# The order of the projections inside a hybrid layer's mixer

### What is the reference?

```python
def hybrid_layer(h, p_i, ...):
    h = h + 0.5 * swiglu(rmsnorm(h, ffn1_norm), ffn1_w_gate, ffn1_w_up, ffn1_w_down)
    u = rmsnorm(h, mix_norm)
    z = u @ w_in
    m_qk, m_v, m_o, m_i, m_f, a_q, a_k, a_v, g_m, g_a = jnp.split(z, offs, axis=-1)
    ...
    hm = mlstm_chunkwise(mq, mk, mv, ig, lf)            # recurrent branch, 4 heads of 256
    hm = head_rmsnorm(hm, m_out_norm.reshape(M_HEADS, M_HEAD_DIM)).reshape(bsz, t, M_WIDTH)
    hm = (jax.nn.sigmoid(m_o.astype(jnp.float32)) * hm).astype(h.dtype)

    aq = head_rmsnorm(a_q.reshape(bsz, t, A_Q_HEADS, A_HEAD_DIM), a_q_norm).astype(h.dtype)
    ak = head_rmsnorm(a_k.reshape(bsz, t, A_KV_HEADS, A_HEAD_DIM), a_k_norm).astype(h.dtype)
    av = a_v.reshape(bsz, t, A_KV_HEADS, A_HEAD_DIM)
    ha = swa_gqa_sinks(aq, ak, av, a_sinks)             # attention branch, 16 heads of 64

    merged = jax.nn.sigmoid(g_m) * (hm @ w_branch_m) + jax.nn.sigmoid(g_a) * (ha @ w_branch_a)
    h = h + merged @ w_out
    ...
```

### Which lines change?

Four things move, on TensorE, ScalarE and VectorE alike; no operation of the computation is added or dropped.

- The four blocks of `gm` go between the heads: after each of them TensorE does the scores of the next head and the values of this one. ScalarE's sigmoids of `gm` go between its work on the heads, and their result lies in another buffer (`sig_m`).
- `aq` and `ak` go ahead of `hmT` and `bm`.
- The transposes of queries and keys follow `bm`.
- `ga` goes behind them, right ahead of attention.

```diff
--- before.py
+++ after.py
@@ -332,6 +332,7 @@
         sig_o = view(9352, TT, D)
         m_arg, m_s = view(11440, 2, 384), view(12208, 2, 384)
         sig_g, merged = view(3200, TT, D), view(5248, TT, D)
+        sig_m = n_prob_a.rearrange("p a b c -> p (a b c)").rearrange("p (t n) -> p t n", t=TT)
         qn, kn, kT, av = view(7296, TT, D), view(9344, TT, 512), view(1152, AKV, T), view(2176, TT, 256)
         qT = view(10368, KT, T)
         squares = [W[:, 12416:12928], W[:, 2688:3200]]
@@ -806,26 +807,27 @@
                             ins = mm(o[:, 0:MHD + 1], m_s[:, h % 2, lo:lo + P], v_ext[:, n, h, :], n == 0, n == tt)
                         close_unit(("mn", h, tt), ins)
 
-                for h in range(MH + 1):
-                    if h < MH:
-                        mscores(h)
-                    if h:
-                        mvalues(h - 1)
-                tokens_by_features("gm", KT, O_GM, D, range(2), x_op(xh), x_op(xl), "act", wb)
+                def head_step(h):
+                    if h + 1 < MH:
+                        mscores(h + 1)
+                    mvalues(h)
+
+                mscores(0)
+                tokens_by_features("gm", KT, O_GM, D, range(2), x_op(xh), x_op(xl), "act", wb, after=head_step)
+                tokens_by_features("aq", KT, O_AQ, D, range(2), x_op(xh), x_op(xl), "dve", wb)
+                tokens_by_features("ak", KT, O_AK, BANK, range(2), x_op(xh), x_op(xl), "dve", wb)
                 pe.wait_ge(out_of(("mn", MH - 1, 1)), emptied(("mn", MH - 1, 1)))
                 ready = features_of("hmT", U, range(2))
                 tokens_by_features("bm", KT, 0, D, range(2), hid(yh, T), hid(yl, T), "dve",
                                    lambda *k: lblock(a["w_branch_m_2"], *k), ready=ready)
 
-                tokens_by_features("aq", KT, O_AQ, D, range(2), x_op(xh), x_op(xl), "dve", wb)
-                tokens_by_features("ak", KT, O_AK, BANK, range(2), x_op(xh), x_op(xl), "dve", wb)
-                tokens_by_features("ga", KT, O_GA, D, range(2), x_op(xh), x_op(xl), "act", wb)
                 pe.wait_ge(out_of(("aq", 1, 1)), emptied(("aq", 1, 1)))
                 for u in range(4):
                     transposes(("qT", u), "act", [qn[:, tt, kt * P:(kt + 1) * P] for kt in (2 * u, 2 * u + 1) for tt in range(TT)])
                 pe.wait_ge(out_of(("ak", 0, 1)), emptied(("ak", 0, 1)))
                 for u in range(2):
                     transposes(("kT", u), "act", [kn[:, tt, j * P:(j + 1) * P] for j in (2 * u, 2 * u + 1) for tt in range(TT)])
+                tokens_by_features("ga", KT, O_GA, D, range(2), x_op(xh), x_op(xl), "act", wb)
                 pe.wait_ge(out_of(("kT", 1)), emptied(("kT", 1)))
 
                 def ascores(n):
@@ -1184,17 +1186,11 @@
                             act.wait_ge(dve_part.sem, dve_part.next())
                             act_(U[:, tt, (h - 1) * MHD:h * MHD], o[:, 0:MHD], ACT.Square, scale=small[:, 88:89],
                                                accum_out=small[:, 89:90]).then_inc(act_part.sem, act_part.up())
-                for c in range(2):
-                    for tt in range(TT):
-                        act.wait_ge(psum_full.sem, filled(("gm", c, tt)))
-                        act_(sig_g[:, tt, c * BANK:(c + 1) * BANK], bank_of(("gm", c, tt)), ACT.Sigmoid, scale=rms[tt]).then_inc(act_out.sem, act_out.up())
-                for u in range(4):
-                    act.wait_ge(psum_full.sem, filled(("hmT", u)))
-                    o = bank_of(("hmT", u))
-                    for j in range(2):
-                        ins = act_(yh[:, (2 * u + j) * T:(2 * u + j + 1) * T], o[:, j * T:(j + 1) * T],
-                                   scale=vt[:, V_MO + 2 * u + j:V_MO + 2 * u + j + 1])
-                    ins.then_inc(act_part.sem, act_part.up())
+                    if h in (1, 3):
+                        c = h // 2
+                        for tt in range(TT):
+                            act.wait_ge(psum_full.sem, filled(("gm", c, tt)))
+                            act_(sig_m[:, tt, c * BANK:(c + 1) * BANK], bank_of(("gm", c, tt)), ACT.Sigmoid, scale=rms[tt]).then_inc(act_out.sem, act_out.up())
 
                 for name in (("aq", 0), ("aq", 1), ("ak", 0)):
                     for tt in range(TT):
@@ -1207,11 +1203,13 @@
                             act.wait_ge(squares_used.sem, squares_used.next())
                         act_(squares[tt][:, 0:n], o[:, 0:n], ACT.Square, scale=rms[tt]).then_inc(act_part.sem, act_part.up())
                 act.wait_ge(squares_used.sem, squares_used.next(2))
-                act.wait_ge(out_of(("bm", 1, 1)), emptied(("bm", 1, 1)))
-                for c in range(2):
-                    for tt in range(TT):
-                        act.wait_ge(psum_full.sem, filled(("ga", c, tt)))
-                        act_(sig_g[:, tt, c * BANK:(c + 1) * BANK], bank_of(("ga", c, tt)), ACT.Sigmoid, scale=rms[tt]).then_inc(act_out.sem, act_out.up())
+                for u in range(4):
+                    act.wait_ge(psum_full.sem, filled(("hmT", u)))
+                    o = bank_of(("hmT", u))
+                    for j in range(2):
+                        ins = act_(yh[:, (2 * u + j) * T:(2 * u + j + 1) * T], o[:, j * T:(j + 1) * T],
+                                   scale=vt[:, V_MO + 2 * u + j:V_MO + 2 * u + j + 1])
+                    ins.then_inc(act_part.sem, act_part.up())
                 for u in range(4):
                     act.wait_ge(psum_full.sem, filled(("qT", u)))
                     o = bank_of(("qT", u)).rearrange("p (j t) -> p j t", j=2)
@@ -1220,6 +1218,10 @@
                     act.wait_ge(psum_full.sem, filled(("kT", u)))
                     o = bank_of(("kT", u)).rearrange("p (j t) -> p j t", j=2)
                     act_(kT[:, 2 * u:2 * u + 2, :], o, scale=vt[:, V_AK:V_AK + 1]).then_inc(act_out.sem, act_out.up())
+                for c in range(2):
+                    for tt in range(TT):
+                        act.wait_ge(psum_full.sem, filled(("ga", c, tt)))
+                        act_(sig_g[:, tt, c * BANK:(c + 1) * BANK], bank_of(("ga", c, tt)), ACT.Sigmoid, scale=rms[tt]).then_inc(act_out.sem, act_out.up())
                 for n in range(len(a_groups) + LAG):
                     if n < len(a_groups):
                         qt, heads = a_groups[n]
@@ -1739,17 +1741,6 @@
                                                             op0=ALU.mult, op1=ALU.mult).then_inc(dve_out.sem, dve_out.up())
                     if h:
                         mvalues(h - 1)
-                for u in range(4):
-                    low_scaled(("hmT", u), (V_MO + 2 * u, V_MO + 2 * u + 1),
-                               lambda j: yl[:, (2 * u + j) * T:(2 * u + j + 1) * T], lambda j: yh[:, (2 * u + j) * T:(2 * u + j + 1) * T])
-                dve.wait_ge(out_of(("gm", 1, 1)), emptied(("gm", 1, 1)))
-                for c in range(2):
-                    for tt in range(TT):
-                        cols = slice(c * BANK, (c + 1) * BANK)
-                        keep_up(("bm", c, tt))
-                        dve.wait_ge(psum_full.sem, filled(("bm", c, tt)))
-                        v.tensor_tensor(merged[:, tt, cols], bank_of(("bm", c, tt)), sig_g[:, tt, cols], ALU.mult).then_inc(dve_out.sem, dve_out.up())
-
                 for name in (("aq", 0), ("aq", 1), ("ak", 0)):
                     for tt in range(TT):
                         keep_up((*name, tt))
@@ -1773,6 +1764,16 @@
                             v.scalar_tensor_tensor(out=dst[:, :, 0, :], in0=x, scalar=rms[tt], in1=r, op0=ALU.mult, op1=ALU.mult)
                             v.scalar_tensor_tensor(out=dst[:, :, 1, :], in0=x, scalar=rms[tt], in1=r, op0=ALU.mult,
                                                    op1=ALU.mult).then_inc(dve_out.sem, dve_out.up())
+                for u in range(4):
+                    low_scaled(("hmT", u), (V_MO + 2 * u, V_MO + 2 * u + 1),
+                               lambda j: yl[:, (2 * u + j) * T:(2 * u + j + 1) * T], lambda j: yh[:, (2 * u + j) * T:(2 * u + j + 1) * T])
+                dve.wait_ge(out_of(("gm", 1, 1)), emptied(("gm", 1, 1)))
+                for c in range(2):
+                    for tt in range(TT):
+                        cols = slice(c * BANK, (c + 1) * BANK)
+                        keep_up(("bm", c, tt))
+                        dve.wait_ge(psum_full.sem, filled(("bm", c, tt)))
+                        v.tensor_tensor(merged[:, tt, cols], bank_of(("bm", c, tt)), sig_m[:, tt, cols], ALU.mult).then_inc(dve_out.sem, dve_out.up())
                 v.tensor_scalar(small[:, 232:248], sink, float(AHD) ** 0.5, None, ALU.mult).then_inc(dve_own.sem, dve_own.up())
                 dve.wait_ge(dve_own.sem, dve_own.now())
                 for n in range(len(a_groups) + N_LAG):
```

### What does the profiler show before the change?

One profiled execution on the slowest core, in us unless ns is written; L12 is line 12 of the kernel. 1 busy time (PEld: TensorE's weight loads), 2 busy tenths in 40 slices (PEclk: granted clock), 3 DMA queues, 4 the chain that ended last, 5 costly groups with the idle time before them and its releaser, 6 DMA issues.

```text
span 2924.2 us, 34915 instructions
## 1 busy us (share of the span) xinstructions
PE 2752.2 (94%) x13475; PEld 2209.9 (76%) x13475; DVE 1892.6 (65%) x2173; ACT 566.0 (19%) x1224; POOL 125.4 (4%) x118
## 2 busy tenths in 40 slices
PE   5999999799997997899899999999989999999998
PEld 3777776577776764789688877788878887878887
DVE  3455456455437357787776968587677687766766
ACT  2111110311111135212110231311020013131101
POOL 0000000000001002200000001010000000000100
PEclk8999999899998998999999999699999999978999
DMA  6332422344334443455454535155455454433643
GB/s 244 130 110 78 158 101 87 97 135 167 140 107 124 145 123 73 131 188 189 155 175 169 163 129 172 45 184 182 147 192 184 166 168 139 158 102 101 203 160 136
DMA packets 251850, 420.65 MB, mean 144 GB/s; under 512 B 35576, under 2 KB 93376, under 8 KB 251680
## 3 DMA queue, kind: packets, MB, share of 16 engines
q1 hardware_dynamic: 247824, 410.09, 42.9%
q0 software_dynamic: 2720, 5.14, 0.6%
q10 hardware_dynamic: 1136, 3.12, 0.3%
HBM read 417.27 MB, written 1.05 MB: 143 GB/s over the span
## 4 chain that ended last, share of the span: by engine, by line
PE 60%; issue 28%; DVE 5%; DMA 2%; POOL 2%; ACT 1%; SPq 1%; ACTq 0%; POOLq 0%; DVEq 0%
PE psum L406 57%; PE psum L420 2%; POOL small L1872 2%; DVE wgt_lo L1291 1%; SPq L1963 1%; DMA W<-nat_rpb 1%; DVE wgt_hi L1289 1%; DMA raw<-ada_w 1%; ACT psum L916 1%; ACT xh L916 0%; DMA raw<-nat_w_in 0%; DMA raw<-mlp_w 0%; POOL W L1912 0%; PE psum L627 0%; ACT W L916 0%
## 5 line engine op out<-in xcount | busy, mean ns | idle before, releaser
L1291 DVE TENSOR_TENSOR wgt_lo<-raw,wgt_hi 128x2048 fp32r<-128x2048 f32 (+2 forms) x352 | 776.1, 2205 | 12.1
L406 PE MATMUL psum<-wgt_hi,xh 128*128 128x512 f32 (+2 forms) x1824 | 704.3, 386 | 13.3 <-DVE wgt_lo L1291 8.0
L406 PE MATMUL psum<-wgt_lo,xh 128*128 128x512 f32 (+2 forms) x1824 | 695.3, 381 | 0.0
L406 PE MATMUL psum<-wgt_hi,xl 128*128 128x512 f32 (+2 forms) x1824 | 695.2, 381 | 0.0
L1289 DVE CAST wgt_hi<-raw 128x2048 fp32r<-128x2048 f32 (+2 forms) x352 | 415.5, 1180 | 334.2 <-PE psum L406 122.3
L406 PEld LDWEIGHTS psum<-wgt_hi,xh 128*128 128x128 f32 x1824 | 346.9, 190 | 93.1 <-issue 20.2
L406 PEld LDWEIGHTS psum<-wgt_hi,xl 128*128 128x128 f32 x1824 | 346.6, 190 | 66.5
L406 PEld LDWEIGHTS psum<-wgt_lo,xh 128*128 128x128 f32 x1824 | 346.8, 190 | 64.8 <-issue 1.0
L406 PE MATMUL psum<-wgt_hi,yh 128*128 128x512 f32 x944 | 371.8, 394 | 7.5 <-DVE wgt_lo L1291 4.9
L406 PE MATMUL psum<-wgt_hi,yl 128*128 128x512 f32 x944 | 367.8, 390 | 0.0
L406 PE MATMUL psum<-wgt_lo,yh 128*128 128x512 f32 x944 | 367.6, 389 | 0.0
(11 more groups left out here) (172 smaller groups left out, 2059.9 us busy)
## 6 DMA issues: line engine op xcount, KB each, us to landing
raw<-mlp_w SPq DMA_DIRECT2D x64, 1024.0 KB, 5.3
raw<-w_in SPq DMA_DIRECT2D x60, 1024.0 KB, 5.0
raw<-ada_w SPq DMA_DIRECT2D x48, 1024.0 KB, 7.3
raw<-ffn_w_gate SPq DMA_DIRECT2D x40, 1024.0 KB, 5.1
raw<-ffn_w_up SPq DMA_DIRECT2D x40, 1024.0 KB, 5.1
raw<-ffn_w_down SPq DMA_DIRECT2D x40, 1024.0 KB, 5.0
raw<-ret_w_in SPq DMA_DIRECT2D x24, 1024.0 KB, 5.3
raw<-nat_w_in SPq DMA_DIRECT2D x12, 1024.0 KB, 5.3
```

Source lines behind the costliest of these rows:

```text
L406: return pe.matmul(o, l, r, start=start_, stop=stop, skip_group_check=True)
L1291: v.tensor_tensor(wgt_lo[:, s % RING, :size], r, wgt_hi[:, s % RING, :size], ALU.subtract).then_inc(split_done.sem, split_done.up())
```

### How fast was the old version?

| | |
|---|---|
| median of three runs | 2924.24 us (2920.22 to 2925.92) |
| profiled execution: its own time, its span | 2926.24 us, 2924.2 us |
| TensorE (PE) busy | 2752.2 us, 94% |
| VectorE (DVE) busy | 1892.6 us, 65% |
| ScalarE (ACT) busy | 566.0 us, 19% |
| mean granted TensorE clock | 0.954 of full speed |
| mixer of the first layer, heads to the first attention scores | about 1708 to 1842 us of the span |

### Did it help?

Change in run time: +0.36%.

The new order takes 2935.66 us (median of 20 runs, 2930.78 to 2940.31) against 2924.95 us before (20 runs): a ratio of 1.0036, 95% interval 1.0029 to 1.0044, or about 10.7 us more. The profiled execution took 2931.87 us, with a span of 2930.1 us and a mean granted clock of 0.951.

What follows compares the result with a forecast made beforehand. No engine was taken as saturated throughout; VectorE's queue delays the recurrent projection. TensorE idle roughly 14 us against 11 loses 2 to 3 us a layer, about 5 over two: 2929 us, 8 in 10 between 2915 and 2941.

Steps and rivals of the forecast that it cites:

- the sum of VectorE's queue: Ahead of the recurrent projection: four heads (29 us), ten splits (35), six tiles (at most 20), about 84 us plus waits.
- the fillers cover the waits they meet: In the heads and ahead of attention, four moved gate blocks each should cover TensorE's wait, 9 us a layer in all.
- 14 us of idle TensorE in the new order: Three places, mostly ahead of the recurrent projection: VectorE's 84 us plus waits against TensorE's 70 us leaves roughly 14 us idle.
- Two to three us lost a layer: From the heads to attention: the net loss a layer, about 5 us over two layers.
- Its two terms: TensorE's idle time from the heads to attention: roughly 14 us in the new order, 11 us in the old.
- The way to the other side: VectorE's splits fit into waits counted as its work; recurrent projection starts on time, most of 9 us kept: about 2912 us.

### Why was the prediction right on the direction and too low on the size?

The prediction was 2929 us, about 5 us slower (0.16%), and the measured change is 10.7 us (2924.95 to 2935.66, ratio 1.0036, 95% interval 1.0029 to 1.0044). The time lies in its range of 2915 to 2941 us, but that range reaches from 9 us faster to 17 us slower and by itself says little; of its chances, within 0.2% had 0.40 and slower, which came, 0.38.

- **The main cause.** VectorE works its queue in order, and the new order puts the low part of the recurrent output, an operand of the recurrent projection, behind four heads, ten weight splits, four query tiles and two key tiles. In the trace it begins at 1791.5 us, 84.8 us after VectorE's first work of the heads; the prediction had counted 84 us and two or three of waits. TensorE, ready with the transposes at 1782.6, starts the recurrent projection at 1792.45, after 9.8 us of waiting. With 11 us a layer of VectorE's subtraction taken away (seven eighths of it, on the query and key blocks) the new order took 2916.2 us, about 20 us less; the same cut in the old order was worth 5 us. With the recurrent output's transposes, its high part on ScalarE and its low part on VectorE put ahead of the key tiles, the new order took 2923.8 us, 14 us less. The Trainium skill ("TensorE: Matmul & The Clock Gate", Part 1, on queue depths) calls the queues of ScalarE and VectorE strictly first in, first out; the timeline agrees, with the operations in the program's order up to 1791.5.

- **A second queue, which the prediction left out.** The high part of the same operand stood in ScalarE's queue behind a wait for VectorE's work on the key tiles: it began at 1789.53 us, after 7.8 us of waiting, and the low part needs it. So a new place in VectorE's queue alone could have gained at most 2.0 us; ScalarE's order had to move with it. This wait too ends with VectorE's key tiles, so that the sum of VectorE's queue came out right without it.

- **That the fillers cover the waits they meet: right, but the first was worth nothing by itself.** TensorE's 7.0 us of waiting in the heads went to zero, and so did 1.7 us ahead of the attention scores. With the recurrent gate alone put between the heads, and all else in the old order, the wait came back as 10.5 us ahead of the recurrent output's transposes, and the kernel was slower than before by 0.16% (0.06 to 0.26%). VectorE has the same work in both orders (92.1 and 92.5 us busy in the stretch); filling TensorE's gap does not make it end sooner, and splitting the filler's blocks makes the heads end later, 45.9 us after their start instead of 30.0 us. The filler ahead of attention, and the other moves, were not run alone.

- **14 us of idle TensorE in the new order: about right.** The prediction set VectorE's 84 us against 70 us of TensorE's work up to the projection. The trace has 84.8 and 70.6 us in the first layer, 84.8 and 73.1 us in the second. Over the whole stretch from the heads to the first attention scores TensorE was idle for 12.6 to 15.2 us in the two layers of three traces, against 10.6 and 10.7 us before, for which the prediction had 11.

- **Two to three us lost a layer: too low.** In that stretch the new order takes 3.2 to 4.5 us more a layer in three traces (134.9 to 135.8 us, against 131.3 and 132.0), 6.8 to 7.7 us in both, where the prediction had 5 us. Its two terms came out near: TensorE's idle time grew by 1.9 to 4.5 us (the prediction: 14 against 11). The term that it put at nothing is TensorE's clock behind the long wait: the four projection blocks took 23.6 to 24.5 us, where four blocks at full clock took 21.8, with a granted clock of 0.50 to 0.62 in windows of 5 us at their start. Only part of that is new: the old order had a half-clock stretch as well, 4 us at 0.52 behind the wait in the heads. The larger part of the miss, 3 to 4 us over the kernel, lies outside this stretch, where the prediction expected no change.

- **What stays open.** The stretches explain 6.8 to 7.7 of 10.7 us. The traced executions themselves differ by less than the medians, by 5.6 to 8.8 us (2931.9, 2935.0 and 2934.6 against 2926.2): the one before was 1.3 us above its median, those of the new order 0.7 to 3.8 us below theirs. Between the first layer's scores and the second's heads, where the code is the same, the new order took 625.7 to 626.7 us and the kernel before 624.5; but the old order with VectorE's subtraction cut took 628.2 there, so the order is not shown to be the reason. These last 3 to 4 us have no cause here.

- **The way to the other side.** Named was that the splits fit into waits that had been counted as VectorE's work, so that the projection starts on time and the time falls to 2912 us. Such waits there were: VectorE was busy for only 58.7 of the 84.8 us, because the 7.2 us counted for a head and the 3.3 us for a query tile hold its waits for ScalarE and GpSimd (1.8 us in each query tile, for GpSimd). But the splits stand between heads and tiles in VectorE's program, not inside them, and so none filled a wait. Whether splits put inside them would start the projection on time was not run. ScalarE's two extra table loads a layer (1.28 us each, for the sigmoid between the exponentials) delayed nothing in the first layer's timeline: VectorE spent that time on a split.

### What carries over to other kernels?

Before filling one engine's gap, add up the other engine's queue to the next point where the two meet, with the waits inside it: if that queue is the longer one, the filler only moves the wait, and if it needs that engine's help itself it lengthens it. When work is reordered, look at what now stands ahead of the one small operand that a large stage waits for, on every engine that makes a part of it; here its place behind two key tiles and two splits decided between 3 us faster and 10.7 us slower than the old order. A stage that gives the busier helper time to catch up, as the recurrent projection did between the gate and the queries, does work in the schedule that no row shows.

### What did the runs show of the hardware that was not expected?

After 9.8 us without matmuls in the first layer and 9.6 us in the second, the projection's first matmuls started 0.43 us apart instead of 0.23 us, for 3 to 4 us in the first trace of the new order and for about 5 us in the first layer of the two others. After a wait of 3.0 us for a split a lower granted clock shows in five of the six layers traced (0.51 to 0.54 over 6 us in the second layers, 0.51 from 2517 to 2523 in the first trace; 0.67 and 0.70 over 5 us in two first layers), and not in the first trace's first layer (1.00 from 1757 to 1762). It cost next to nothing: the low part of the recurrent output began 84.8 to 84.9 us after VectorE's first work of the heads in all six, because VectorE set the pace up to there.
